# A two-layer decoder trunk on one core: the last output products of the second token tile in two column halves ahead of the router

## The chip, the cores and the metric

The kernel runs on one core of one Trainium2 chip. The metric is the device time of one execution in microseconds (us), the median of several runs.

## The reference

Two layers over 256 tokens of width 1,024 in float32: a gated short convolution and a dense SwiGLU, then stick-breaking attention and a top-2-of-8 expert SwiGLU. The change lies where the attention's output projection ends and the router of the expert layer begins.

```python
# layer 1, cut
x = x + o @ b_w_o[j]                      # 256 x 1024, inner 1024
h = rms_norm(x, g_ffn[i])
logits = (h @ w_router).astype(jnp.float32)   # 256 x 8
top_val, top_idx = lax.top_k(logits, TOP_K)
top_w = jax.nn.softmax(top_val, axis=-1)
...
for e in range(N_EXPERTS):                # D_FF_EXPERT = 2816
    y = y + gates[:, e:e + 1] * swiglu(h, w_gu[e], w_down[e])
x = x + y
...
return rms_norm(x, g_final)
```

## The kernel before

The 256 tokens are two tiles (t = 0, 1) of 128. Every large product is three fp32r matmuls of a high and a low part. ScalarE (ACT) makes the high part of a loaded half unit (128 x 1024) and VectorE (DVE) the low part, in a ring of six halves; both engines also do the elementwise work between the stages. The last four inner blocks (kt 4 to 7) of the output projection are run for tile 0 first, then for tile 1. VectorE adds each tile's result to `x` in two column halves; TensorE (PE) transposes the new `x` and multiplies it with the router's weights, while ScalarE squares it. Sums, ranks and one-hot rows follow on VectorE, the chosen rows are gathered by matmuls, and the experts start. Each engine runs its own instructions strictly in the order written, so a wait holds up all that is behind it.

Of the kernel before, what the change touches and what calls it, by code (L numbers as in the profile page):

```python
# [27 lines left out]
ALU = mybir.AluOpType  # L28
ACT = mybir.ActivationFunctionType
AX = mybir.AxisListType  # L30

P = 128
SEQ = 256
D = 1024
KT = D // P
# [6 lines left out]
NE = 8  # L42
# [14 lines left out]
U_WO = U_Q + 4  # L57
U_MOE = U_WO + 4
# [72 lines left out]
def trunk(nc, x_in, g_mix, g_ffn, g_final, w_in, conv_w, w_out, g_kv, w_kv, w_q, w_o,  # L131
          ffn_gu, ffn_down, w_router, moe_gu, moe_down, out):
    with ExitStack() as ctx:
        def sb(name, shape, dt=F32):
            return ctx.enter_context(nc.sbuf_tensor(name, shape, dt))

        def sem(name):
            return ctx.enter_context(nc.semaphore(name))
# [5 lines left out]
        x = sb("x", [P, TT, D])  # L144
# [12 lines left out]
        before = sb("before", [P, P])  # L157
        ones = sb("ones", [P, P])
        iota = sb("iota", [P, P])
        rrow = sb("rrow", [P, SEQ])  # L160
        rrow2 = sb("rrow2", [P, SEQ])
        diag = sb("diag", [P, TT, P])
        onehot_r = sb("onehot_r", [P, TT, P], F32R)
        onehotT = sb("onehotT", [P, TT, P], F32R)
# [76 lines left out]
        act_flat = act_sb[:, :, :].rearrange("p a n -> p (a n)")  # L241
        actT_flat_hi = actT_hi[:, :, :].rearrange("p a n -> p (a n)")
        actT_flat_lo = actT_lo[:, :, :].rearrange("p a n -> p (a n)")

        def two(row):

            return row.rearrange("p (a n) -> p a n", a=2)
# [20 lines left out]
        ident_done, const_done = sem("ident_done"), sem("const_done")  # L268
        vecT_ps, vecT_done = sem("vecT_ps"), sem("vecT_done")
        y0_done, x_ready = sem("y0_done"), sem("x_ready")  # L270
        std_done, rstd_done, rrow_ps, rrow_done = sem("std_done"), sem("rstd_done"), sem("rrow_ps"), sem("rrow_done")
        diag_done = sem("diag_done")
        tr_done = sem("tr_done")
# [48 lines left out]
        def ring(at):  # L322

            return slice((at % SPLIT) * HALF, (at % SPLIT + 1) * HALF)
# [193 lines left out]
        def _(act):  # L518
            def split(u, reg=0, units=0, loads=0, halves=(0, 1)):

                s = slot_of(u)
                act.wait_ge(raw_in[s], lin(reg, 32 * loads, landed(u)))
                for h in halves:
                    at = 2 * u + h
                    if at >= SPLIT:

                        act.wait_ge(half_used, lin(reg, 2 * units, at - SPLIT + 1))
                    act.activation(whi[:, ring(at)], slot(s)[:, h * HALF:(h + 1) * HALF],  # L528
                                   ACT.Copy).then_inc(hi_done, 1)

            def square(n, t, scratch):

                act.activation(scratch, two(x[:, t]), ACT.Square, accum_out=ssq[:, n, t:t + 1])
                act.drain()
# [183 lines left out]
            def deviation_of(t):  # L718
                act.activation(std[:, 3, t:t + 1], ssq[:, 3, t:t + 1], ACT.Sqrt, bias=eps_col,
                               scale=1.0 / D).then_inc(std_done, 1)  # L720

            def x_columns(t):
                act.wait_ge(tr_done, TR_NORMS - 4 + 2 * t + 2)
                if t == 1:
                    act.wait_ge(logits_ps, 1)
                act.activation(hTf[:, 1, :], ps[:, 2 * t + 1, :], ACT.Copy).then_inc(xT_a, 1)

            def x_high(t):
                act.wait_ge(rstd_done, 3 + t + 1)
# [7 lines left out]
            square(3, 0, two(hflat_hi[:, 0:D]))  # L737
            deviation_of(0)
            x_columns(0)
            split(U_MOE + 1, halves=(0,))  # L740
            x_high(0)
            split(U_MOE + 1, halves=(1,))
            act.wait_ge(x_ready, 12)
            square(3, 1, two(hflat_hi[:, 0:D]))
            x_columns(1)
            deviation_of(1)
            x_high(1)
            act.preload_act_table(ACT.Exp)
            split(U_MOE + 2, halves=(0,))
# [85 lines left out]
        def _(dve):  # L835
            def split(u, reg=0, units=0, halves=(0, 1)):

                s = slot_of(u)
                for h in halves:
                    at = 2 * u + h  # L840
                    dve.wait_ge(hi_done, lin(reg, 2 * units, at + 1))
                    dve.tensor_tensor(wlo[:, ring(at)], slot(s)[:, h * HALF:(h + 1) * HALF], whi[:, ring(at)],  # L842
                                      ALU.subtract).then_inc(lo_done, 1)
# [64 lines left out]
            def add_result(u, n, t):  # L908

                if t == 0:  # L910
                    dve.wait_ge(y0_done, n + 1)
                else:
                    dve.wait_ge(half_used, 2 * u + 2)
                for c in range(2):
                    xs = x[:, t, 512 * c:512 * c + 512]
                    dve.tensor_tensor(xs, xs, ps[:, 2 * t + c, :], ALU.add).then_inc(x_ready, 1)  # L916
# [201 lines left out]
            def x_columns(t):  # L1118

                dve.wait_ge(tr_done, TR_NORMS - 4 + 2 * t + 1)  # L1120
                if t == 1:
                    dve.wait_ge(logits_ps, 1)
                dve.tensor_copy(hTf[:, 0, :], ps[:, 2 * t, :]).then_inc(xT_v, 1)

            def inverse_of(t):

# [9 lines left out]

            x_columns(0)
            inverse_of(0)
            split(U_MOE + 1, halves=(0,))
            x_low(0, 0)  # L1140
            x_low(0, 1)
            add_result(U_MOE - 1, 2, 1)
            x_columns(1)
            split(U_MOE + 1, halves=(1,))
            inverse_of(1)
            dve.wait_ge(rstd_done, 5)
            dve.wait_ge(logits_ps, 2)
            for t in range(TT):
                dve.tensor_scalar(logits[:, t], ps[:, 6, NE * t:NE * (t + 1)], rstd[:, 3, t:t + 1], None, ALU.mult)
            dve.drain()  # L1150

            mine = logits.unsqueeze(3).to_broadcast([P, TT, NE, NE])
# [139 lines left out]
        def _(pe):  # L1292
            def product(to, left, right, first, last):

                pe.matmul(to, left[0], right[0], start=first, stop=False, skip_group_check=True)  # L1295
                pe.matmul(to, left[0], right[1], start=False, stop=False, skip_group_check=True)  # L1296
                return pe.matmul(to, left[1], right[0], start=False, stop=last, skip_group_check=True)  # L1297

            def half(at, reg=0, units=0):

                pe.wait_ge(lo_done, lin(reg, 2 * units, at + 1))
                return ring(at).start

            def weights(start, n):
                return whi[:, start:start + n], wlo[:, start:start + n]
# [25 lines left out]
            def rows_product(r0, left, banks, first, last):  # L1331
                for c in range(2):
                    mm = product(ps[:, banks[c], :], left, weights(r0 + 512 * c, 512), first, last)
                return mm

            def k_rows_last(units, left, before, at=None):


                halves = [(2 * u + h, kt0 + h, first and h == 0) for u, kt0, first in units for h in range(2)]
                for t in range(TT):  # L1340
                    for n, (number, kt, first) in enumerate(halves):
                        end = n == len(halves) - 1
                        if t == 1 and n == (len(halves) - 1 if at is None else at):
                            before()
                        last = rows_product(half(number), left(kt, t), (2 * t, 2 * t + 1), first, end)
                        if t == 1:
                            last.then_inc(half_used, 1)
                        elif end:
                            last.then_inc(y0_done, 1)
# [13 lines left out]
            def mix_left(kt, t):  # L1363
                return mixT_hi[:, kt, t * P:(t + 1) * P], mixT_lo[:, kt, t * P:(t + 1) * P]
# [10 lines left out]
            def transposes(n, t):  # L1375

                for q in (2 * t, 2 * t + 1):
                    pe.wait_ge(x_ready, 4 * (n - 1) + q + 1)
                    transpose_quarter(q)
# [36 lines left out]
            def keep_warm_r(n):  # L1416

                for _ in range(n):
                    pe.matmul(ps[:, 5, :], before_r[:, :], ones_r[:, :].unsqueeze(1).to_broadcast([P, 4, P]),
                              start=True, stop=True)  # L1420
# [191 lines left out]
            def late_left(kt, t):  # L1612
                pe.wait_ge(ol_done, kt // 2 + 1)
                return mix_left(kt, t)
# [6 lines left out]
            for r in range(1, KT + 2):  # L1621
# [10 lines left out]
                    out_rows(0, (0, 1))  # L1632
                if r >= 8:
                    out_rows(1, (r - 8,))
            k_rows_last([(U_WO + 2, 4, False), (U_WO + 3, 6, False)], late_left, lambda: transposes(3, 0), at=1)

            def logits_of(t):

                pe.wait_ge(rw_done, 1)
                for kt in range(KT):  # L1640
                    if kt == 0:
                        pe.wait_ge(xT_v, t + 1)
                    if kt == 4:
                        pe.wait_ge(xT_a, t + 1)
                    last = pe.matmul(ps[:, 6, NE * t:NE * (t + 1)], hTf[:, kt // 4, P * (kt % 4):P * (kt % 4 + 1)],  # L1645
                                     rw[:, kt, :], start=(kt == 0), stop=(kt == KT - 1))
                last.then_inc(logits_ps, 1)

            logits_of(0)
            transposes(3, 1)  # L1650
            keep_warm_r(2)
            logits_of(1)
            keep_warm_r(8)

            pe.wait_ge(sel_done, 1)
# [126 lines left out]
```

## Time and profile before

| what | value |
|---|---|
| median of three runs | 1192.39 us (1192.28 to 1192.5) |
| profiled execution's own time | 1192.57 us |
| span in its profile | 1190.8 us |
| PE busy | 1172.1 us (98%) |
| DVE busy | 964.9 us (81%) |
| ACT busy | 833.2 us (70%) |
| chain that ended last | PE 96%, DVE 1%, ACT 1%, DMA 1% |

The busy time says how long an engine had work under way. The chain is followed back from the last instruction, at each step to what released it. The router stage lies at about 411 to 431 us of the span, and the experts' products at 431 to about 1182 us.

### The profile page before, as it was taken

The page shows a single profiled execution, that of the slowest core. Times are in us where ns is not written, and L with a number is a line of the kernel's source. Part 1 is how long each engine was busy: PE and PEld are TensorE (multiplying, and loading weights), DVE is VectorE, ACT ScalarE, POOL GpSimd, SP SyncE. Part 2 cuts the span into 40 slices and gives each one's busy share as a digit, 9 for nine tenths or more (in the row PEclk, how much of TensorE's full clock was granted, in tenths as well). Part 3 has the DMA queues.
Part 4 walks back from the last instruction along what each step waited for, and adds up shares of the span by engine and source line. Part 5 has one row for each costly group of instructions (what it writes and reads, how often), then busy time and mean ns, then how long its engine had stood idle before and what let it go on. Part 6 is the DMA issues. An engine that isn't in the chain of part 4 may idle for free.

```text
span 1190.8 us, 18817 instructions
## 1 busy us (share of the span) xinstructions
PE 1172.1 (98%) x5898; PEld 988.6 (83%) x5898; DVE 964.9 (81%) x1083; ACT 833.2 (70%) x946; POOL 67.0 (6%) x110
## 2 busy tenths in 40 slices
PE   8999999999998999999999999999999999999997
PEld 8998888887897788888888888888888888888885
DVE  5876655556647589899999999999999999989996
ACT  6445544445647578788788788888878878878885
POOL 1000000000000051001001001001001001001000
PEclk9999999999999999999999999999999999999999
DMA  7672656567440299999999999999999999999980
GB/s 249 199 261 86 232 187 201 176 216 278 152 168 1 101 399 396 389 387 386 389 391 382 389 387 373 389 392 357 389 393 362 393 388 360 394 386 361 394 298 36
DMA packets 185688, 359.18 MB, mean 302 GB/s; under 512 B 12020, under 2 KB 71476, under 8 KB 185652
## 3 DMA queue, kind: packets, MB, share of 16 engines
q1 hardware_dynamic: 182832, 348.99, 80.7%
q0 software_dynamic: 2016, 7.34, 2.3%
q10 hardware_dynamic: 804, 2.39, 0.5%
q8 instruction: 20, 0.33, 0.1%
q14 instruction: 16, 0.13, 0.0%
HBM read 351.86 MB, written 6.82 MB: 301 GB/s over the span
## 4 chain that ended last, share of the span: by engine, by line
PE 96%; DVE 1%; ACT 1%; DMA 1%; issue 0%; ACTq 0%; DVEq 0%; SPq 0%
PE ps L1295 30%; PE ps L1297 30%; PE ps L1296 30%; PE ps L1401 1%; PE ps L1372 1%; PE ps L1407 1%; DMA x<-in_x 1%; PE ps L1689 1%; PE ps L1589 0%; PE ps L1671 0%; PE ps L1645 0%; DVE wlo L842 0%; ACT whi L528 0%; PE ps L1572 0%; PE ps L1602 0%
## 5 line engine op out<-in xcount | busy, mean ns | idle before, releaser
L842 DVE TENSOR_TENSOR wlo<-raw,whi 128x1024 fp32r<-128x1024 f32 x658 | 784.6, 1223 | 151.4 <-ACT whi L528 132.8
L528 ACT ACTIVATE whi<-raw 128x1024 fp32r<-128x1024 f32 x657 | 685.9, 1059 | 234.6 <-PE ps L1297 232.3
L1295 PE MATMUL ps<-whi,hT_hi 128*128 128x512 f32 x912 | 361.7, 397 | 0.4 <-DVE hT_lo L874 0.4
L1297 PE MATMUL ps<-whi,hT_lo 128*128 128x512 f32 x912 | 356.4, 391 | 0.0
L1296 PE MATMUL ps<-wlo,hT_hi 128*128 128x512 f32 x912 | 355.7, 390 | 0.0
L1297 PEld LDWEIGHTS ps<-whi,hT_lo 128*128 128x128 f32 x912 | 171.5, 188 | 36.7
L1295 PEld LDWEIGHTS ps<-whi,hT_hi 128*128 128x128 f32 x912 | 171.7, 188 | 34.5 <-DVE hT_lo L874 0.8
L1296 PEld LDWEIGHTS ps<-wlo,hT_hi 128*128 128x128 f32 x912 | 171.9, 188 | 34.1
L1295 PE MATMUL ps<-whi,actT_hi 128*128 128x512 f32 x440 | 172.3, 392 | 0.0
L1297 PE MATMUL ps<-whi,actT_lo 128*128 128x512 f32 x440 | 171.5, 390 | 0.0
L1296 PE MATMUL ps<-wlo,actT_hi 128*128 128x512 f32 x440 | 171.3, 389 | 0.0
L1297 PEld LDWEIGHTS ps<-whi,actT_lo 128*128 128x128 f32 x440 | 82.6, 188 | 17.3
L1295 PEld LDWEIGHTS ps<-whi,actT_hi 128*128 128x128 f32 x440 | 82.6, 188 | 17.3 <-issue 0.2
L1296 PEld LDWEIGHTS ps<-wlo,actT_hi 128*128 128x128 f32 x440 | 82.6, 188 | 16.6
L1295 PE MATMUL ps<-hT_hi,whi 128*128 128x256 f32 x256 | 72.9, 285 | 0.1
L1297 PE MATMUL ps<-hT_hi,wlo 128*128 128x256 f32 x256 | 72.4, 283 | 0.0
L1296 PE MATMUL ps<-hT_lo,whi 128*128 128x256 f32 x256 | 72.4, 283 | 0.0
L1295 PEld LDWEIGHTS ps<-hT_hi,whi 128*128 128x128 f32 x256 | 49.1, 192 | 0.4 <-issue 0.3
L1296 PEld LDWEIGHTS ps<-hT_lo,whi 128*128 128x128 f32 x256 | 49.1, 192 | 0.0
L1297 PEld LDWEIGHTS ps<-hT_hi,wlo 128*128 128x128 f32 x256 | 49.1, 192 | 0.0
L551 ACT ACTIVATE act_sb<-ps 128x512 f32<-128x512 f32 x40 | 24.0, 600 | 14.6 <-PE ps L1297 14.6
L463 POOL TENSOR_TENSOR xq<-x,raw 128x512 f32<-128x512 f32 x4 | 5.1, 1283 | 409.3 <-DVE x L916 409.3
(234 smaller groups left out, 825.8 us busy)
## 6 DMA issues: line engine op xcount, KB each, us to landing
raw<-in_moe_w_gu SPq DMA_DIRECT2D x352, 512.0 KB, 8.4
raw<-in_moe_w_down SPq DMA_DIRECT2D x176, 512.0 KB, 8.3
raw<-in_ffn_w_gu SPq DMA_DIRECT2D x44, 512.0 KB, 4.7
raw<-in_a_w_in SPq DMA_DIRECT2D x24, 512.0 KB, 4.5
raw<-in_ffn_w_down SPq DMA_DIRECT2D x22, 512.0 KB, 3.8
raw<-in_w_kv SPq DMA_DIRECT2D x16, 512.0 KB, 9.6
raw<-in_a_w_out SPq DMA_DIRECT2D x8, 512.0 KB, 8.9
raw<-in_b_w_q SPq DMA_DIRECT2D x8, 512.0 KB, 4.1
```

The source lines that it names most:

```text
L463: pool.tensor_tensor(xq[:, t, cols], x[:, t, cols], g_row[:, cols], ALU.mult).then_inc(gx_done, 1)
L528: act.activation(whi[:, ring(at)], slot(s)[:, h * HALF:(h + 1) * HALF], ACT.Copy).then_inc(hi_done, 1)
L551: act.activation(act_flat, ps[:, 4, :], ACT.Silu).then_inc(silu_done, 1)
L842: dve.tensor_tensor(wlo[:, ring(at)], slot(s)[:, h * HALF:(h + 1) * HALF], whi[:, ring(at)], ALU.subtract).then_inc(lo_done, 1)
L1295: pe.matmul(to, left[0], right[0], start=first, stop=False, skip_group_check=True)
L1296: pe.matmul(to, left[0], right[1], start=False, stop=False, skip_group_check=True)
L1297: return pe.matmul(to, left[1], right[0], start=False, stop=last, skip_group_check=True)
L1372: last = pe.transpose(ps[:, q, k * P:(k + 1) * P], x[:, q // 2, kt * P:(kt + 1) * P], ident[:, :])
L1401: last = pe.transpose(ps[:, 6, s * P:(s + 1) * P], act_flat[:, s * P:(s + 1) * P], ident[:, :])
L1407: last = pe.transpose(ps[:, bank, s * P:(s + 1) * P], act_sb[:, buf, s * P:(s + 1) * P], ident[:, :])
L1689: last = pe.transpose(ps[:, 2 + q, k * P:(k + 1) * P], hTf[:, q, k * P:(k + 1) * P], ident[:, :])
```

## The change

Tile 1's products of kt 4 to 7 run in two passes: first the columns 0 to 511 for all four kt, then the columns 512 to 1023. Each column half then has its own sum, its own transposes, its own squares and its own part of the logits. Tile 0's transposes move to kt 5 of the first pass; tile 0's logits run after the transposes of tile 1's second half, between the two parts of tile 1's logits. Tile 1's columns get buffers of their own (`act_sb` and the two rows of the new `xT_last`, in which `rrow` and `rrow2` now lie), its logits get bank 4, and the two filler matmuls ahead of its logits are gone. On ScalarE both halves of the next unit's split now stand behind the squares of tile 1's first half, and the rows of tile 0 ahead of them; on VectorE one half of that split and the copy of transposed columns stand ahead of the second sum.

```diff
+        y1_left = sem("y1_left")
...
+        xT = ((hTf[:, 0, :], hTf[:, 1, :]), (act_flat, xT_last[:, :]))
...
@@ -721,9 +723,7 @@
 
             def x_columns(t):
                 act.wait_ge(tr_done, TR_NORMS - 4 + 2 * t + 2)
-                if t == 1:
-                    act.wait_ge(logits_ps, 1)
-                act.activation(hTf[:, 1, :], ps[:, 2 * t + 1, :], ACT.Copy).then_inc(xT_a, 1)
+                act.activation(xT[t][1], ps[:, 2 * t + 1, :], ACT.Copy).then_inc(xT_a, 1)
 
             def x_high(t):
                 act.wait_ge(rstd_done, 3 + t + 1)
@@ -737,13 +737,18 @@
             square(3, 0, two(hflat_hi[:, 0:D]))
             deviation_of(0)
             x_columns(0)
-            split(U_MOE + 1, halves=(0,))
             x_high(0)
-            split(U_MOE + 1, halves=(1,))
+            act.wait_ge(x_ready, 11)
+            act.activation(hflat_hi[:, 0:512], x[:, 1, 0:512], ACT.Square, accum_out=ssq_c[:, 0, 1:2])
+            act.drain()
+            act.activation(bias_c[:, 1:2], ssq_c[:, 0, 1:2], ACT.Identity, bias=eps_col, scale=1.0 / D)
+            split(U_MOE + 1)
             act.wait_ge(x_ready, 12)
-            square(3, 1, two(hflat_hi[:, 0:D]))
+            act.activation(hflat_hi[:, 512:1024], x[:, 1, 512:1024], ACT.Square, accum_out=ssq_c[:, 1, 1:2])
             x_columns(1)
-            deviation_of(1)
+            act.drain()
+            act.activation(std[:, 3, 1:2], ssq_c[:, 1, 1:2], ACT.Sqrt, bias=bias_c[:, 1:2],
+                           scale=1.0 / D).then_inc(std_done, 1)
             x_high(1)
             act.preload_act_table(ACT.Exp)
             split(U_MOE + 2, halves=(0,))
@@ -1118,9 +1123,7 @@
             def x_columns(t):
 
                 dve.wait_ge(tr_done, TR_NORMS - 4 + 2 * t + 1)
-                if t == 1:
-                    dve.wait_ge(logits_ps, 1)
-                dve.tensor_copy(hTf[:, 0, :], ps[:, 2 * t, :]).then_inc(xT_v, 1)
+                dve.tensor_copy(xT[t][0], ps[:, 2 * t, :]).then_inc(xT_v, 1)
 
             def inverse_of(t):
 
@@ -1136,17 +1139,20 @@
 
             x_columns(0)
             inverse_of(0)
-            split(U_MOE + 1, halves=(0,))
+            dve.wait_ge(y1_left, 1)
+            dve.tensor_tensor(x[:, 1, 0:512], x[:, 1, 0:512], ps[:, 2, :], ALU.add).then_inc(x_ready, 1)
             x_low(0, 0)
             x_low(0, 1)
-            add_result(U_MOE - 1, 2, 1)
+            split(U_MOE + 1, halves=(0,))
             x_columns(1)
+            dve.wait_ge(half_used, 2 * (U_WO + 3) + 2)
+            dve.tensor_tensor(x[:, 1, 512:1024], x[:, 1, 512:1024], ps[:, 3, :], ALU.add).then_inc(x_ready, 1)
             split(U_MOE + 1, halves=(1,))
             inverse_of(1)
             dve.wait_ge(rstd_done, 5)
             dve.wait_ge(logits_ps, 2)
             for t in range(TT):
-                dve.tensor_scalar(logits[:, t], ps[:, 6, NE * t:NE * (t + 1)], rstd[:, 3, t:t + 1], None, ALU.mult)
+                dve.tensor_scalar(logits[:, t], ps[:, (6, 4)[t], 0:NE], rstd[:, 3, t:t + 1], None, ALU.mult)
             dve.drain()
 
             mine = logits.unsqueeze(3).to_broadcast([P, TT, NE, NE])
@@ -1632,24 +1638,39 @@
                     out_rows(0, (0, 1))
                 if r >= 8:
                     out_rows(1, (r - 8,))
-            k_rows_last([(U_WO + 2, 4, False), (U_WO + 3, 6, False)], late_left, lambda: transposes(3, 0), at=1)
-
-            def logits_of(t):
+            def logits_of(t, kts=range(KT)):
 
                 pe.wait_ge(rw_done, 1)
-                for kt in range(KT):
+                for kt in kts:
                     if kt == 0:
                         pe.wait_ge(xT_v, t + 1)
                     if kt == 4:
                         pe.wait_ge(xT_a, t + 1)
-                    last = pe.matmul(ps[:, 6, NE * t:NE * (t + 1)], hTf[:, kt // 4, P * (kt % 4):P * (kt % 4 + 1)],
+                    last = pe.matmul(ps[:, (6, 4)[t], 0:NE], xT[t][kt // 4][:, P * (kt % 4):P * (kt % 4 + 1)],
                                      rw[:, kt, :], start=(kt == 0), stop=(kt == KT - 1))
-                last.then_inc(logits_ps, 1)
-
+                if kt == KT - 1:
+                    last.then_inc(logits_ps, 1)
+
+            late = [(2 * (U_WO + 2) + n, 4 + n) for n in range(4)]
+            for number, kt in late:
+                last = rows_product(half(number), late_left(kt, 0), (0, 1), False, kt == KT - 1)
+            last.then_inc(y0_done, 1)
+            for number, kt in late:
+                if kt == 5:
+                    transposes(3, 0)
+                last = product(ps[:, 2, :], mix_left(kt, 1), weights(ring(number).start, 512), False, kt == KT - 1)
+            last.then_inc(y1_left, 1)
+            for number, kt in late:
+                if kt == 6:
+                    pe.wait_ge(x_ready, 11)
+                    transpose_quarter(2)
+                product(ps[:, 3, :], mix_left(kt, 1), weights(ring(number).start + 512, 512), False,
+                        kt == KT - 1).then_inc(half_used, 1)
+            logits_of(1, range(4))
+            pe.wait_ge(x_ready, 12)
+            transpose_quarter(3)
             logits_of(0)
-            transposes(3, 1)
-            keep_warm_r(2)
-            logits_of(1)
+            logits_of(1, range(4, KT))
             keep_warm_r(8)
 
             pe.wait_ge(sel_done, 1)
```

## Rows read from the trace of the kernel before

**Rows 1.** Timeline, router stage: start us, length us, engine, line, operation, tiles, count.

```profile
412.38 1.06 ACT L533 ACTIVATE hT_hi<-x 128x1024 fp32r<-128x1024 f32 x1 [3.55 <-DVE x L916]
...
414.27 1.05 ACT L528 ACTIVATE whi<-raw 128x1024 fp32r<-128x1024 f32 x1
...
415.36 1.23 DVE L842 TENSOR_TENSOR wlo<-raw,whi 128x1024 fp32r<-128x1024 f32 x1 [1.27 <-ACT whi L528]
...
417.83 1.28 DVE L916 TENSOR_TENSOR x<-x,ps 128x512 f32<-128x512 f32 x2
...
419.58 0.69 DVE L1123 COPY hTf<-ps 128x512 f32<-128x512 f32 x1 [0.48 <-PE ps L1372]
...
420.42 1.92 PE L1645 MATMUL ps<-rw,hTf 128*128 128x8 f32 x16
```

**Rows 2.** Stages: from:to us, length, busy time of each engine, PEclk, DMA share, GB/s.

```profile
431.00:434.00 3.00, 3.00 (x9) 2.33 (x9) 2.44 (x3) 2.61 (x3) 2.54 (x6) 0.58 1.03 390
...
600.00:800.00 200.00, 200.00 (x916) 165.79 (x915) 185.90 (x190) 162.93 (x174) 12.02 (x12) 1.00 1.05 386
```

More of the change, by code:

```diff
@@ L159, in trunk @@
         iota = sb("iota", [P, P])
-        rrow = sb("rrow", [P, SEQ])
-        rrow2 = sb("rrow2", [P, SEQ])
+        xT_last = sb("xT_last", [P, 2 * SEQ])
+        rrow, rrow2 = xT_last[:, 0:SEQ], xT_last[:, SEQ:2 * SEQ]
         diag = sb("diag", [P, TT, P])
```

## The prediction

> From the start of the experts PE is busy without a gap [rows 2], so what the router stage gains or loses reaches the end whole. Before, tile 1's logits end on PE at 422.34 us [rows 1], and every step after them waits for them.
>
> The change is meant to let transposes and logits of tile 1 begin while its last products still run. The products stay the same in number. By the spacing of 0.227 us between them, the first pass should end near 415.0 us, its sum (0.64, half of the 1.28) near 415.7, and the second pass, with the transposes of the first half inside it, near 418.1. But the order written on VectorE takes this back: the copy of tile 1's transposed columns and the second sum stand behind a half split whose high part ScalarE makes only after the first half's square. ScalarE: square and its read about 0.8 (by the 1.06 for twice the columns), bias 0.28, high part 1.05 [rows 1], so to 418.1. VectorE: low part 1.23, columns 0.69, second sum 0.64 [rows 1], so columns at 420.1 and sum at 420.7. PE stands idle from 418.1 to 420.1, then runs half of tile 1's logits (0.95), four transposes (0.45), tile 0's logits (1.9) and the last 0.95: to 424.3 us, about 1.9 us later than before.
>
> The clock is the open term. Before, the experts' first products fell in a stretch with a granted clock of 0.58 [rows 2], 0.43 instead of 0.23 us each, for some 3.4 us. The new idle time may bring such a stretch into the logits (about 1.3 us more); a later start of the experts may also miss part of the old one (0.7 us less). I add 0.2 us for both.
>
> The strongest way to no loss: the experts start behind the slow stretch, whose whole cost of about 1.9 us is then saved, and the time is 1192.3 us.
>
> I predict 1194.5 us, with a range of 1192.6 to 1196.6 us. Chances: faster by over 0.2% 0.05, within 0.2% 0.50, slower by over 0.2% 0.45.

## The result

The changed kernel took 1199.6 us, median of four runs (1198.17 to 1201.01), against 1192.34 us before (1192.25 to 1192.5): a ratio of 1.0051 with a 95% interval of 1.0038 to 1.0065. (The ratios here and below are estimates on record from all runs; they are not the quotient of the two medians, which is 1.0061 here.) It is slower, outside the predicted range of 1192.6 to 1196.6 us. Both kernels have times at two levels: the changed one near 1198.2 and 1200.9 us, with a mean granted clock of 0.995 and 0.989, the one before, on the chips of the experiments, near 1192.6 and 1195.1 us, with 0.995 or more at both. In the first measurement all four runs of the kernel before lay at its lower level, so each experiment below is read against the runs of before made with it on its own chip.

| profiled execution | before | after |
|---|---|---|
| time of the execution | 1192.57 us | 1198.17 us |
| span | 1190.8 us | 1196.4 us |
| start of tile 0's sum | 411.06 us | 411.93 us |
| from there to the end of the span | 779.7 us | 784.5 us |

So 0.87 us of the 5.6 us lie ahead of everything that the change moves. They arise in the first 26 us: one group of matmuls that starts at 24.16 us before starts at 25.03 us after. These are windows of the opening of the kernel before (columns as in rows 2):

```profile
8.00:10.00 2.00, 1.51 (x7) 1.51 (x8) 1.82 (x3) 2.00 (x8) 0.00 (x0) 0.56 1.10 348
10.00:12.00 2.00, 2.00 (x13) 2.00 (x12) 2.00 (x10) 2.00 (x9) 0.00 (x0) 0.59 1.10 349
12.00:14.00 2.00, 2.00 (x19) 2.00 (x19) 2.00 (x6) 1.77 (x3) 0.00 (x0) 1.00 1.10 348
```

and the same windows of the changed kernel:

```profile
8.00:10.00 2.00, 1.60 (x8) 1.60 (x9) 1.95 (x3) 2.00 (x8) 0.00 (x0) 1.00 1.10 364
10.00:12.00 2.00, 2.00 (x11) 2.00 (x10) 2.00 (x9) 2.00 (x8) 0.00 (x0) 1.00 1.10 348
12.00:14.00 2.00, 2.00 (x13) 2.00 (x12) 2.00 (x5) 1.77 (x3) 0.00 (x0) 1.00 1.10 348
```

Between 12 and 14 us PE ran 13 matmuls in place of 19, at the pace of the 13 that the kernel before ran between 10 and 12 us at a recorded clock of 0.59, though this trace records 1.00. Over ten profiled executions the start of tile 0's sum lay between 410.96 and 412.30 us, and both ends of that belong to variants of the changed kernel. This part is scatter of the opening and is left out below: times of the router stage are counted from the start of tile 0's sum.

The timeline of the changed kernel in the router stage (columns as in rows 1; L921, L1143 and L1149 are sums, L1137 tile 0's low parts, L1126 the copy of the columns, L1649 the logits, L1425 fillers, L1167 the ranks, L1677 the first matmul that uses them):

```profile
411.93 1.28 DVE L921 TENSOR_TENSOR x<-x,ps 128x512 f32<-128x512 f32 x2 [1.72 <-PE ps L1303]
...
416.05 0.69 DVE L1143 TENSOR_TENSOR x<-x,ps 128x512 f32<-128x512 f32 x1 [1.08 <-PE ps L1303]
...
416.65 2.44 DVE L1137 SCALAR_TENSOR_TENSOR mix_lo<-xq,small,mix_hi 128x512 fp32r<-128x512 f32 x2
...
416.82 1.73 POOL L465 TENSOR_TENSOR xq<-x,raw 128x512 f32<-128x512 f32 x1 [1.21 <-DVE x L1143]
...
417.77 1.99 ACT L530 ACTIVATE whi<-raw 128x1024 fp32r<-128x1024 f32 x2
...
419.02 1.21 DVE L847 TENSOR_TENSOR wlo<-raw,whi 128x1024 fp32r<-128x1024 f32 x1
...
420.16 0.68 DVE L1126 COPY act_sb<-ps 128x512 f32<-128x512 f32 x1
420.76 0.67 DVE L1149 TENSOR_TENSOR x<-x,ps 128x512 f32<-128x512 f32 x1
420.98 1.03 PE L1649 MATMUL ps<-rw,act_sb 128*128 128x8 f32 x8 [1.77 <-DVE act_sb L1126]
...
422.33 2.55 PE L1649 MATMUL ps<-rw,hTf 128*128 128x8 f32 x16
...
424.74 1.85 PE L1649 MATMUL ps<-rw,xT_last 128*128 128x8 f32 x8
...
426.45 3.76 PE L1425 MATMUL ps<-ones_r,before_r 128*128 128x512 f32 x8
...
428.58 0.18 DVE L1167 TENSOR_SCALAR sel_r<-small 128x16 fp32r<-128x16 f32 x1
...
430.01 0.21 PE L1677 MATMUL ps<-sel_r,before_r 128*128 128x8 f32 x1
```

The rows of the kernel before that these are compared with (L1134 is tile 0's low parts, L1419 the fillers, L1161 the ranks, L1656 their first matmul):

```profile
416.50 1.41 DVE L1134 SCALAR_TENSOR_TENSOR mix_lo<-xq,small,mix_hi 128x512 fp32r<-128x512 f32 x2
...
422.20 2.10 PE L1419 MATMUL ps<-ones_r,before_r 128*128 128x512 f32 x8
...
424.32 0.17 DVE L1161 TENSOR_SCALAR sel_r<-small 128x16 fp32r<-128x16 f32 x1
...
424.55 0.27 PE L1656 MATMUL ps<-sel_r,before_r 128*128 128x8 f32 x1 [0.26 <-DVE sel_r L1161]
```

In the changed kernel PE stands still for 1.77 us until the copy of L1126, which comes behind tile 0's low parts and the half split. The second sum (L1149) ends at 421.43 us, 9.50 us after the start of the stage; before it was 8.05 us [rows 1]. Eight logits matmuls take 1.03 us at 420.98 and 1.85 us at 424.74, and the fillers 3.76 us (2.10 before). The windows of the changed kernel show the clock:

```profile
419.00:421.00 2.00, 0.23 (x2) 0.05 (x1) 2.00 (x4) 0.76 (x1) 0.00 (x0) 1.00 1.05 386
421.00:423.00 2.00, 2.00 (x19) 2.00 (x19) 1.56 (x2) 1.19 (x3) 1.49 (x1) 1.00 1.06 389
423.00:430.00 7.00, 7.00 (x27) 6.24 (x27) 2.23 (x11) 4.90 (x9) 0.69 (x1) 0.52 1.05 394
...
434.00:437.00 3.00, 2.70 (x21) 2.62 (x22) 1.67 (x7) 0.83 (x3) 1.56 (x7) 1.00 1.05 386
437.00:440.00 3.00, 3.00 (x15) 2.45 (x14) 3.00 (x5) 2.01 (x2) 2.57 (x4) 1.00 1.05 386
```

The slow stretch that lay in the experts' first products [rows 2] now lies in the logits, the fillers and the ranks, and is twice as long (6.8 us, from 423.3 to 430.1, in place of 3.4). The experts start at 436.32 us at full clock.

### The profile page after: what moved, and what is told of

It reads as the page before. It is cut to its first block, busy times and chain, and to the rows that moved or that the text cites. A ratio compares the mean times of both kernels' runs of the same rounds, so it can differ in the third digit from the quotient of the medians.

```text
span 1196.4 us, 18811 instructions
## 1 busy us (share of the span) xinstructions
PE 1175.9 (98%) x5896; PEld 991.2 (83%) x5896; DVE 965.0 (81%) x1083; ACT 833.8 (70%) x949; POOL 67.9 (6%) x110
## 4 chain that ended last, share of the span: by engine, by line
PE 94%; DVE 2%; POOLq 1%; ACT 1%; issue 1%; DMA 1%; POOL 0%; ACTq 0%; DVEq 0%; SPq 0%
PE ps L1301 30%; PE ps L1303 29%; PE ps L1302 29%; PE ps L1407 1%; DVE wlo L847 1%; PE ps L1378 1%; PE ps L1413 1%; DMA x<-in_x 1%; PE ps L1710 1%; PE ps L1595 0%; PE ps L1649 0%; DVE mix_lo L1137 0%; PE ps L1425 0%; ACT whi L530 0%; POOLq L474 0%
## 5 line engine op out<-in xcount | busy, mean ns | idle before, releaser
L847 DVE TENSOR_TENSOR wlo<-raw,whi 128x1024 fp32r<-128x1024 f32 x658 | 783.8, 1222 | 150.4 <-ACT whi L530 131.9
```

## The experiments

All profiles are compared by this table: us from the start of tile 0's sum, each from the timeline of one profiled execution, whose own time stands in the second column. An execution of the same kernel can differ from it: of the wait filled, three fillers and two fillers in, the profiled one is at or within 0.2 us of the slowest.

| kernel | its time | second sum ends | logits end | ranks ready (VectorE) | ranks' first matmul | experts start | end of span |
|---|---|---|---|---|---|---|---|
| before | 1192.57 | 8.05 | 11.28 | 13.26 | 13.49 | 19.86 | 779.7 |
| changed | 1198.17 | 9.50 | 14.66 | 16.65 | 18.08 | 24.39 | 784.5 |
| changed, run again | 1198.40 | 9.49 | 14.64 | 16.63 | 18.05 | 24.39 | 784.6 |
| second sum first | 1195.34 | 7.97 | 11.26 | 14.56 | 14.79 | 21.20 | 781.3 |
| wait filled | 1199.06 | 9.48 | 13.14 | 15.12 | 15.87 | 25.32 | 786.3 |
| three fillers | 1200.94 | 9.50 | 14.97 | 16.96 | 17.19 | 26.81 | 787.5 |
| before, two fillers out | 1194.36 | 8.05 | 11.28 | 13.27 | 14.64 | 20.94 | 780.8 |
| changed, two fillers in | 1203.13 | 9.49 | 16.09 | 18.08 | 19.51 | 28.96 | 790.0 |
| second sum first, two fillers in | 1195.76 | 8.00 | 12.86 | 14.84 | 16.27 | 22.77 | 783.0 |
| the same, and the half split later | 1195.13 | 8.00 | 11.75 | 13.74 | 15.11 | 21.37 | 781.2 |

### The changed kernel again

> The changed kernel once more, nothing edited. Its four runs fell near 1198.2 us (twice) and near 1200.9 us (twice), while the kernel before stayed within 0.25 us. In the trace of a 1198.17 us run all of the opening up to the end of attention runs 0.87 us later than in the trace of before, though its instructions are the same, and the rest of the loss lies in the router stage. If the two levels come from where the clock's slow stretches fall in the opening, a run of the other level differs from this trace in its first 30 us and nowhere else. If they come from the router stage, the difference appears between 411 and 460 us. Expected: 1198 to 1201 us.

1198.34 us (1198.03 to 1201.27) against 1194.87 us for before on this chip, ratio 1.0050 (1.0031 to 1.0069). The profiled execution is again one of the lower level, and its router stage repeats the first trace to 0.03 us at each mark up to the experts. Where the upper level comes from isn't shown by it. The executions of the changed kernel at that level have a mean granted clock of 0.989 in place of 0.993 to 0.995, so they spend longer at half clock; where, no trace of this kernel shows.

### The second sum ahead, on VectorE alone

```diff
+            x_columns(1)
+            dve.wait_ge(half_used, 2 * (U_WO + 3) + 2)
+            dve.tensor_tensor(x[:, 1, 512:1024], x[:, 1, 512:1024], ps[:, 3, :], ALU.add).then_inc(x_ready, 1)
             x_low(0, 0)
             x_low(0, 1)
             split(U_MOE + 1, halves=(0,))
-            x_columns(1)
-            dve.wait_ge(half_used, 2 * (U_WO + 3) + 2)
-            dve.tensor_tensor(x[:, 1, 512:1024], x[:, 1, 512:1024], ps[:, 3, :], ALU.add).then_inc(x_ready, 1)
             split(U_MOE + 1, halves=(1,))
```

> On VectorE alone the copy of tile 1's first transposed columns and the second sum are moved ahead of tile 0's two low parts and the half split. Theory: the whole loss begins with PE's idle 1.8 us, which comes from that order. Then the second sum ends near 419.8 us in place of 421.4, PE has no idle time before tile 1's logits, the granted clock stays at 1.00 through them, and they end near 423.2 us in place of 426.6: 1192 to 1193.5 us. Rival, that the cost lies in the passes, the moved transposes or the missing two fillers themselves: the slow clock stays and the time stays above 1196 us.

1194.69 us (1194.46 to 1198.56) beside 1194.87 us for before, ratio 1.0014 (1.0002 to 1.0026), and 3.65 us below the changed kernel on the same chip. The expected 1192 to 1193.5 us was missed. The nearness to the kernel before is in part luck of the draw: 8 of its 15 runs here lay near 1195.1 us. Seven of the ten runs of this kernel took 1194.46 to 1195.34 us, where the faster runs of before took 1192.49 to 1193.34, so about 2 us of the loss are left. Timeline of this kernel:

```profile
419.38 0.95 PE L1649 MATMUL ps<-rw,act_sb 128*128 128x8 f32 x8
419.58 0.69 DVE L1146 TENSOR_TENSOR x<-x,ps 128x512 f32<-128x512 f32 x1 [0.69 <-PE ps L1303]
...
420.81 1.85 PE L1649 MATMUL ps<-rw,hTf 128*128 128x8 f32 x16
...
422.52 1.04 PE L1649 MATMUL ps<-rw,xT_last 128*128 128x8 f32 x8
422.53 2.35 DVE L847 TENSOR_TENSOR wlo<-raw,whi 128x1024 fp32r<-128x1024 f32 x2
...
423.41 3.40 PE L1425 MATMUL ps<-ones_r,before_r 128*128 128x512 f32 x8
...
424.99 0.36 DVE L1155 TENSOR_SCALAR small<-ps,small 128x8 f32<-128x8 f32 x2
```

PE has no idle time ahead of the logits, and they end 11.26 us into the stage, as before (11.28): in this execution the wait, and the slow clock inside the logits, are gone with that order. Two things are left. VectorE comes to read the logits (L1155) only 1.4 us after their end (0.1 us before), behind two half splits (L847). And the clock falls at 423.8 us, just behind the logits, in the fillers: they take 3.40 us, and are done when VectorE has the ranks. As expected it stays at 1.00 through the logits; the stage as a whole stays 1.6 us longer than before.

### The wait filled with work

```diff
+            keep_warm_r(8)
             logits_of(1, range(4))
```

> Eight filler matmuls of 512 columns are put on PE ahead of the first part of tile 1's logits, so that the wait of 1.8 us stays but PE is busy in it; the order on VectorE and ScalarE is left. If the slow clock comes from the idle time, it stays at 1.00 between 423 and 430 us, the logits end near 425.4 us in place of 426.6, the eight fillers behind them take 2.1 us in place of 3.8, and the ranks' matmuls start 2.4 us earlier; a slow stretch at the start of the experts may come back for 1 to 1.9 us: 1195.5 to 1197.5 us. If idle time is not what lowers the clock, the time stays at 1198 us or more.

1196.54 us (1195.42 to 1199.06), ratio to before 1.0024 (1.0012 to 1.0037). The median lies in the expected range. Three of the six runs took 1195.42 to 1195.49 us, with a mean granted clock of 0.995 to 0.997, and three 1197.59 to 1199.06 us, with 0.990 to 0.992; the profile is of the slowest. Windows of it:

```profile
419.00:424.00 5.00, 5.00 (x42) 4.57 (x40) 2.74 (x5) 2.86 (x6) 2.19 (x1) 1.00 1.05 387
424.00:430.00 6.00, 6.00 (x22) 5.09 (x22) 4.34 (x18) 5.26 (x7) 0.00 (x0) 0.56 1.04 399
430.00:441.00 11.00, 11.00 (x42) 10.03 (x42) 5.81 (x19) 3.47 (x5) 6.28 (x21) 0.50 1.04 390
```

In this execution PE is busy throughout, the logits run at full clock and end 1.5 us earlier than in the changed kernel, yet the clock falls at 424.7 us and stays at half until 441.8 us. The ranks' first matmul comes 2.2 us earlier, and the gathers at half clock lose that again: the experts start 0.9 us later. Here the clock fell without idle time ahead of it. But the three faster runs lie about 2.8 us below the faster runs of the changed kernel (1198.03 to 1198.40), at a mean clock no lower: for them the expectation may well have held, and no trace shows where their clock fell.

### Three fillers behind the logits in place of eight

```diff
             logits_of(1, range(4, KT))
-            keep_warm_r(8)
+            keep_warm_r(3)
```

> The changed kernel with three in place of eight filler matmuls behind the logits. In the changed kernel the ranks are ready on VectorE at 428.8 us, but PE, at half clock, is done with its fillers only at 430.2 us. If that queue of fillers is a cost of its own, the ranks' matmuls start near 428.8 us and the time falls by 1.2 to 1.5 us, to about 1197 us. If less work on PE brings a further slow stretch, it comes at the gathers or the first experts and the time is 1198 us or more.

1200.46 us (1199.88 to 1201.06), ratio 1.0059 (1.0043 to 1.0076). The ranks' first matmul comes 0.9 us earlier, at once when the ranks are ready (0.23 us after them, 1.43 in the changed kernel): the fillers at half clock were a queue of their own. So that the fillers are a cost of their own is right, but the time of about 1197 us did not come; the other expected outcome did: the clock stays at half from 422.8 to 443.2 us, through both gathers and the first products, and the experts start 2.4 us later. All four runs have a mean granted clock of 0.988 to 0.990, and their times are those of the slower runs of the changed kernel (1200.83 to 1201.27 us). In the changed kernel the fillers cost 1.2 us, and all four runs without five of them took longer than its faster ones.

### The kernel before without its two fillers

```diff
             transposes(3, 1)
-            keep_warm_r(2)
             logits_of(1)
```

> The kernel before, with only the two filler matmuls ahead of tile 1's logits taken out, as the change also does. They took 0.46 us of PE between the transposes and tile 1's logits, in a time in which PE waits for the copies of the columns anyway. If their removal is what brings the slow clock, the granted clock falls near 423 us instead of 431.6 us, the eight fillers behind the logits take over 3 us in place of 2.1, the ranks' matmuls start about 1 us later and the time rises by 1 to 3 us. If the slow clock comes from the change's own wait, this kernel shows its only slow stretch at the first experts and its time is that of the kernel before within 0.5 us.

1195.79 us (1194.20 to 1197.44) against 1192.74 us for before on this chip, ratio 1.0024 (1.0014 to 1.0034). Timeline of this kernel, and one of its windows:

```profile
422.90 3.67 PE L1419 MATMUL ps<-ones_r,before_r 128*128 128x512 f32 x8
...
425.03 0.17 DVE L1161 TENSOR_SCALAR sel_r<-small 128x16 fp32r<-128x16 f32 x1
...
426.40 0.17 PE L1655 MATMUL ps<-sel_r,before_r 128*128 128x8 f32 x1
```

```profile
422.00:426.00 4.00, 4.00 (x17) 3.34 (x17) 3.02 (x12) 2.99 (x4) 0.00 (x0) 0.62 1.05 386
```

Logits and ranks come to the hundredth of a microsecond as before, but a slow stretch begins at 422.9 us, and a second one at 433.2 us in the experts; the eight fillers take 3.67 us in place of 2.10, and the ranks' matmuls stand behind them for 1.4 us. Two small instructions that filled a gap nobody waited for were worth 1.1 us of the stage. The change takes them out too. Without them the runs lie near 1194.35 and 1197.25 us, where those of before lie near 1192.6 and 1195.4.

### The changed kernel with the two fillers put back

```diff
             transpose_quarter(3)
+            keep_warm_r(2)
             logits_of(0)
```

> The changed kernel with the two filler matmuls put back, between the transposes of tile 1's second half and tile 0's logits; the wait of 1.8 us ahead of tile 1's first logits stays. If the missing fillers bring the slow clock, it stays at 1.00 until after the logits, the ranks' matmuls start about 2 us earlier than the changed kernel's, less the 0.46 us of the fillers: 1196 to 1197 us. If the wait, and what PE does before it, is enough, the clock falls near 423.3 us as before and the time is that of the changed kernel, 1198 to 1201.5 us.

1201.22 us (1199.16 to 1203.27) against 1192.74 us, ratio 1.0063 (1.0041 to 1.0086). With the wait still there the fillers save nothing: the two faster runs took 1199.16 and 1199.32 us, and in the profiled execution, at 1203.13 us, the clock falls at 422.1 us and stays at half until 446.0 us.

### The second sum ahead, with the fillers back, and with the half split later too

Two kernels look at what was left in the one with the second sum ahead. The first puts `keep_warm_r(2)` between `logits_of(0)` and `logits_of(1, range(4, KT))`; the second also makes this edit on VectorE:

```diff
-            split(U_MOE + 1, halves=(1,))
             inverse_of(1)
...
             dve.tensor_scalar(nmax, ismax, -1.0, None, ALU.mult).then_inc(nmax_done, 1)
+            split(U_MOE + 1, halves=(1,))
```

> The kernel with the second sum moved ahead (logits no longer wait), and the two filler matmuls put back between tile 0's logits and the last half of tile 1's. If the missing fillers alone bring the slow clock that began there at 423.6 us, right behind the logits, the clock stays at 1.00 until the experts. The ranks stay about 1.3 us later than in the kernel before, because VectorE still makes the second half split before it reads the logits, so the start of the experts hardly moves: 1193.5 to 1195.5 us. If the clock still falls near 423 to 425 us, small matmuls in a row are enough for it here, fillers or not, and the time stays at 1194.5 us or above.

> As the kernel before this one, and on VectorE also the second half split put behind the ranks. Nothing that VectorE does then stands between tile 1's logits and the ranks. If the two orders on VectorE and the two fillers are the whole cost of the change, the ranks' matmuls start 13.3 to 13.9 us after the start of tile 0's sum (13.5 in the kernel before, 18.1 in the changed one), the experts 19.9 to 20.3 us after it, and the time is that of the kernel before within 1 us. If the column passes have a cost of their own, the ranks start over 14 us after the start of that sum though no engine waits for VectorE, and the time stays over 1 us above.

The first took 1195.86 us (1195.31 to 1199.60), ratio 1.0027 (1.0015 to 1.0038); the second 1196.82 us (1194.95 to 1199.58), ratio 1.0027 (1.0014 to 1.0040); before on that chip 1194.85 us. Neither comes back to the kernel before. In the first, the clock is not held at 1.00 until the experts, as it would be if the missing fillers alone had lowered it: it falls at 421.4 us, 10.4 us after the start of tile 0's sum, and stays at half to 428.2 us. In the second, with the same program on PE, it falls 11.6 us after that start and for 3.4 us only. One profiled execution does not fix where the fall comes. In the second, VectorE is no longer late: the ranks are ready at 13.74 us, 0.48 us after before, which is what the two fillers take. But the clock falls all the same, at 423.8 us, as its windows show:

```profile
419.00:423.00 4.00, 4.00 (x34) 3.76 (x33) 3.52 (x4) 2.60 (x6) 1.71 (x1) 1.00 1.05 387
423.00:427.00 4.00, 4.00 (x17) 3.35 (x16) 3.30 (x13) 3.23 (x4) 0.00 (x0) 0.60 1.05 386
```

The eight fillers take 3.67 us and the ranks' matmul waits 1.4 us behind them. By the expectation's own rule the rearranged stage has a cost of its own; its size is 1.5 us (781.2 against 779.7), of which this filler queue at half clock makes 1.1 us (1.37 in place of 0.23 us from the ranks to their matmul) and the two fillers' own time about 0.5 us. Why the clock falls in this order of small matmuls and not in that of the kernel before is not settled.

## Why the prediction was wrong

**That the order on VectorE takes the gain back: right.** The prediction was that the copy of tile 1's transposed columns and the second sum stand behind a half split, so that PE idles about 2.0 us and the second sum ends 1.6 us later than before. PE idled 1.77 us, and the sum ended 1.45 us later (9.50 us after the start of tile 0's sum, 8.05 before). This is the main cause of the loss: with only these two operations moved ahead on VectorE, and nothing else, the kernel took 1194.69 us, where the changed kernel took 1198.34 and the kernel before 1194.87 us on the same chip (the faster runs of each: about 1194.6, 1198.3 and 1192.7 us). In the profiles that order is worth 3.2 of the 4.7 us that the router stage and all behind it lost. With that order the logits ended 3.4 us later than with the two operations ahead: 1.9 us are the order itself and 1.5 us half clock.

**What VectorE waited for: half right.** The prediction had VectorE wait for ScalarE's high part until 418.1 us (its own terms, 0.8, 0.28 and 1.05 us behind 415.7 us, add up to 417.8). It came about then (418.8 us in a trace that runs 0.87 us late), but VectorE wasn't free to use it sooner: tile 0's two low parts took 2.44 us, while before they took 1.41. The prediction gave them no term; that they ended just when the high part was there is luck. GpSimd's multiplication ran beside them and took 1.73 us; with the low parts moved behind the second sum it took 1.29 us, and they took 2.42 us beside the next multiplication. The variant that mended the order moved the copy and the sum ahead of the low parts and the half split together, so what either costs by itself isn't shown. The Trainium skill, SBUF — State Buffer, section "SBUF: two separate sides", says that a VectorE operation with two SBUF inputs and a GpSimd operation that reads SBUF lock a shared pair of ports against each other; here both were longer wherever they ran side by side, which agrees.

**That the products themselves cost nothing: right.** Their spacing stayed 0.23 us, and the passes with the transposes in them ended as forecast.

**The clock term of 0.2 us: wrong, and the step that failed.** The prediction allowed 1.3 us for a slow stretch in the logits against 0.7 us saved at the experts, and put 0.2 us into the sum. The runs showed 2.9 us in place of the 0.2. The logits were forecast to end 1.9 us later than before and ended 3.4 us later. The terms of the stage, from the marks in the two traces, are these:

- the second sum: +1.45 us
- from its end to the end of the logits: 5.16 in place of 3.23 us, +1.93. Of this about 1.5 us are half clock: from the start of tile 0's logits to the end of all logits it took 4.26 us, and 2.75 us at full clock, in the variant with the second sum ahead. The other 0.4 us are order, as forecast: the transposes stand behind the first part of tile 1's logits, which PE could only start late.
- from the ranks on VectorE to their first matmul: 1.43 in place of 0.23 us, +1.20. Eight fillers stand ahead of it on PE; at half clock they took 3.76 us and not 2.10. The prediction did not have this term at all. Fillers are free only while nothing waits behind them.
- from there to the experts: -0.06 us
- from the experts' start to the end: +0.20 us

They add up to 4.72 us, and with 0.87 us from the opening to the 5.6 us by which the span grew. What is order, 1.8 us, was forecast at 1.9; the other 2.9 us are the clock, the fillers and the experts. The price of a slow stretch in the logits, 1.3 us, was near the 1.5 measured; what was wrong is that it was set off against a saving at the experts that did not come, and that the fillers were left out. What the prediction did not foresee in the last line is that the full clock at the start of the experts returned nothing. Before, eight of their matmuls took 0.40 to 0.43 in place of 0.23 us, about 1.6 us in all; after, none did. But the first product of gate and up parts on VectorE came 15.1 us after the experts' start, not 14.5. (The variant with the second sum ahead and two fillers back, whose experts also started at full clock, shows the same, 15.3 us.) ScalarE began to split for the experts 6.0 us after their start in place of 5.4 (why it was later isn't shown), VectorE waited for it, and PE, now ahead of them, waited for VectorE. Waits of the changed kernel between 404 and 470 us (us in total, times, longest):

```profile
PEld ps L1301 <- DVE wlo L847: 1.5, 2, 1.1
PEld ps L1407 <- DVE act_sb L892: 0.8, 1, 0.8
PE ps L1301 <- DVE actT_lo L896: 0.7, 1, 0.7
```

In the kernel before none of the three is there: by this reading, its slow matmuls at the start had given ScalarE and VectorE the time to get ahead. So the strongest way to no loss that the prediction named, that the experts start behind the slow stretch and save its cost, did happen in its first half and paid nothing.

**What lowered the clock.** The profile of the changed kernel shows it at 1.00 (the upper of its two levels, 2.4 GHz) until 423.3 us and at 0.50 (1.2 GHz) from there to 430.1 us. Ahead of the fall PE had 1.8 us of idle time, then eight logits matmuls, four transposes and the first of tile 0's logits. The Trainium skill, TensorE: Matmul & The Clock Gate, section "What's actually happening", says that the rate is set by how busy PE has been recently and is one of these two; the levels agree. The idle time alone doesn't explain it: with eight fillers in it the clock fell too in the one execution profiled, 2.4 us later (13.8 against 11.4 us after the start of tile 0's sum), and stayed low for 17 us. That execution was the slowest of six, at 1199.06 us; three others took about 1195.45 us, about 2.8 us less than the faster runs of the changed kernel, so the idle time may well be part of it. The two fillers that the change removes don't explain it alone either, though they matter: taken out of the kernel before, they alone brought a slow stretch at 422.9 us and 1195.79 us in place of 1192.74; put back into the changed kernel, they didn't help (1201.22 us). Every profiled arrangement but that of the kernel before had the fall in or right behind the logits. Without any wait for VectorE and with the fillers back the stage still took 1.5 us longer. Two variants with the same program on PE had the fall 10.4 and 11.6 us after the start of tile 0's sum, for 6.8 and 3.4 us, and each variant was profiled once. What in the new order brings the fall, and how much of its place and length is chance, stays open.

**The range.** Its top was 1196.6 us. Beyond the clock term, 0.87 us of scatter in the opening and the upper level of half of the runs (2.7 us above the lower) were not in it. Even without them the loss of the stage, 4.7 us, lies above the 4.2 us that the range allowed.

## What to carry to other kernels

When work is cut in halves so that one engine can start earlier, follow each half through the queue of every other engine: 3.6 us of VectorE work (two low parts and a half split), left ahead of the new hand-over, made PE idle for 1.77 us, and moving the hand-over ahead of it brought back 3.2 of the 4.7 us lost. Filler work on TensorE is part of the schedule: count it at half clock wherever something waits behind it, and don't remove it because the gap that it fills is nobody's wait. A slow stretch that moves away from dense work isn't a gain unless the engines that feed this work are ahead.

## What the runs showed of the hardware

- The granted clock fell to half with PE never idle (the kernel with the wait filled, 424.7 us). Ahead of the fall PE had run 4 us of 8-column matmuls and 128 x 128 transposes, and then fillers for 0.8 us. The stretch at half clock was 3.4 us long in the kernel before, 6.8 us in the changed one and 17.1, 20.5 and 23.9 us in the changed kernel with the wait filled, with three fillers in place of eight, and with the two fillers put back.
- Two 512-column matmuls, 0.46 us of work, decided in the profiled executions whether the kernel before had a slow stretch behind its logits: with them the only one in the stage began at 431.5 us, without them one began at 422.9 us and a second one at the experts, at 433.2 us.
- At half clock eight logits matmuls took 1.85 in place of 0.95 to 1.03 us, so matmuls of 8 columns follow the clock as well.
- Two low parts on VectorE took 2.44 us beside a GpSimd multiplication and 1.41 us without it; the multiplication took 1.73 and 1.29 us.
- Opening code that was the same in both kernels started the stage anywhere in a range of 1.34 us (410.96 to 412.30), with one granted clock record of 1.00 over a stretch in which matmuls ran slow.
